# Prompt attention of a hybrid layer: scores and outputs in two passes instead of three

**Profiler page.** How to read it: one execution, slowest core, us unless ns; L and a number is a source line. 1 busy time by engine, 2 the same in 40 slices (tenths; PEclk the granted TensorE clock), 3 DMA queues, 4 the chain that set the end, 5 groups by cost and what they waited for, 6 DMA issues and landing times.

```text
span 815.9 us, 14392 instructions
## 1 busy us (share of the span) xinstructions
PE 792.6 (97%) x6130; PEld 780.5 (96%) x6130; DVE 473.9 (58%) x555; ACT 370.4 (45%) x423; POOL 96.0 (12%) x164
## 2 busy tenths in 40 slices
PE   8999999999998999999999999999999999999993
PEld 7899999999998989999999999999999999999993
DVE  6654354354455536687873347533773367677966
ACT  7444433433485344466552136422552145555542
POOL 1041041042061000010000200010001100100000
PEclk9999999999999999999999999999999999999997
DMA  6333231231222113967564875667574855925402
GB/s 229 118 98 119 71 94 55 87 92 52 92 69 76 53 53 104 270 181 173 177 207 130 188 199 171 170 176 182 169 197 123 206 184 165 210 72 164 116 1 110
DMA packets 32954, 110.19 MB, mean 135 GB/s; under 512 B 4480, under 2 KB 4480, under 8 KB 32896
## 3 DMA queue, kind: packets, MB, share of 16 engines
q1 hardware_dynamic: 24624, 84.72, 32.0%
q0 software_dynamic: 6016, 21.04, 14.2%
q10 hardware_dynamic: 2256, 3.60, 1.2%
HBM read 94.33 MB, written 4.52 MB: 121 GB/s over the span
## 4 chain that ended last, share of the span: by engine, by line
PE 88%; DVE 7%; ACT 2%; issue 2%; DMA 1%; SPq 0%; DVEq 0%; ACTq 0%
PE psum L1228 23%; PE psum L984 18%; PE psum L990 18%; PE psum L987 18%; PE psum L1037 3%; PE psum L965 2%; PE psum L967 2%; PE psum L966 2%; DVE w_lo L1324 1%; DMA raw<-w_tiles 1%; ACT w_hi L635 1%; DVE work L1348 1%; DVE xt L1750 1%; PE psum L1306 1%; DVE b_lo L1668 0%
## 5 line engine op out<-in xcount | busy, mean ns | idle before, releaser
L643 ACT ACTIVATE w_hi<-raw_more 128x1024 fp32r<-128x1024 f32 x84 | 88.7, 1056 | 136.6 <-PE psum L990 102.6
L984 PE MATMUL psum<-a_hi,w_hi 128*128 128x272 f32 x640 | 135.6, 293 | 2.7 <-DVE a_lo L1338 2.4
L990 PE MATMUL psum<-a_hi,w_lo 128*128 128x272 f32 x640 | 132.8, 289 | 0.0
L987 PE MATMUL psum<-a_lo,w_hi 128*128 128x272 f32 x640 | 132.5, 289 | 0.0
L984 PE MATMUL psum<-b_hi,w_hi 128*128 128x272 f32 x640 | 132.3, 288 | 0.0
L990 PE MATMUL psum<-b_hi,w_lo 128*128 128x272 f32 x640 | 132.2, 288 | 0.0
L987 PE MATMUL psum<-b_lo,w_hi 128*128 128x272 f32 x640 | 132.1, 288 | 0.0
L1332 DVE TENSOR_TENSOR w_lo<-raw_more,w_hi 128x1024 fp32r<-128x1024 f32 x84 | 102.4, 1223 | 36.9 <-ACT w_hi L643 36.6
L1228 PE MATMUL psum<-u_hi,w_hi 128*128 128x272 f32 x560 | 115.9, 288 | 1.1 <-issue 0.9
L1228 PE MATMUL psum<-u_hi,w_lo 128*128 128x272 f32 x560 | 115.7, 288 | 0.0
L1228 PE MATMUL psum<-u_lo,w_hi 128*128 128x272 f32 x560 | 115.5, 287 | 0.0
(11 more groups left out here) (192 smaller groups left out, 987.4 us busy)
## 6 DMA issues: line engine op xcount, KB each, us to landing
raw_more<-w_tiles SPq DMA_DIRECT2D x84, 512.0 KB, 4.3
raw<-w_tiles SPq DMA_DIRECT2D x67, 512.0 KB, 3.5
raw_more<-w_tiles POOLq DMA_DIRECT2D x16, 512.0 KB, 7.2
raw_more<-raw_more POOLq DMA_DIRECT2D x14, 512.0 KB, 8.4
xt<-x_t SPq DMA_DIRECT2D x8, 272.0 KB, 5.1
y_t<-xt SPq DMA_DIRECT2D x8, 272.0 KB, 2.1
raw<-w_tiles POOLq DMA_DIRECT2D x4, 512.0 KB, 7.9
raw_more<-raw POOLq DMA_DIRECT2D x3, 512.0 KB, 6.4
```

What stands on the lines that cost most here:

```text
L643: act.activation(w_hi[:, t % W_RING, :, :].rearrange("p k c -> p (k c)"), src, ACT.Copy)\
L984: pe.matmul(base[:, h, :], w_hi[:, s, wk, :], cols(hi, k, h * HALF, (h + 1) * HALF), start=(opens and q == 0), stop=False, skip_group_chec ...
L987: pe.matmul(base[:, h, :], w_hi[:, s, wk, :], cols(lo, k, h * HALF, (h + 1) * HALF), start=False, stop=False, skip_group_check=True)
L990: mm = pe.matmul(base[:, h, :], w_lo[:, s, wk, :], cols(hi, k, h * HALF, (h + 1) * HALF), start=False, stop=(closes and q == len(ks) - 1), ...
```

**Timings so far.**

- time, median of 3 runs: 817.32 us (816.03 to 822.58)
- the profiled execution's own time: 817.61 us
- its span: 815.9 us
- PE busy: 792.6 us, 97%
- DVE busy: 473.9 us, 58%
- ACT busy: 370.4 us, 45%
- POOL busy: 96.0 us, 12%
- chain that ended last: PE 88%, DVE 7%, ACT 2%, issue 2%, DMA 1%
- mean granted TensorE clock: 0.99 of full speed

**Task.**

```python
def stick_breaking_block(q, k, v, q_pos, k_pos):
    z = jnp.einsum('bqhd,bkhd->bhqk', q, k) * (SB_HEAD_DIM ** -0.5)      # "scores"
    causal = k_pos[None, :] < q_pos[:, None]
    log_not = jnp.where(causal, jax.nn.log_sigmoid(-z), 0.0)
    suffix = lax.cumsum(log_not, axis=3, reverse=True) - log_not         # "sums"
    a = jnp.where(causal, jnp.exp(jax.nn.log_sigmoid(z) + suffix), 0.0)
    return jnp.einsum('bhqk,bkhd->bqhd', a, v)                           # "outputs"
...
xn = rms_norm(x, g_mix)
u, q, k, v, gates = split(xn @ w_in)
x = x + (gate_a * (y_pool @ w_pool_up) + gate_b * (y_sb @ w_sb_up)) @ w_out
x = x + square(relu(rms_norm(x, g_mlp) @ w_up)) @ w_down
x = x + sigmoid(rms_norm(x, g_ple) @ w_ple_gate) * (p @ w_ple_proj)
```

**Patch.** The scores of a head take two passes. The first has 128 rows: the high part of k for this head in its own 64 rows and the low part in the other 64, against the high part of q, which is copied into both halves. The second has the head's own 64 rows: high part of k by low part of q. The outputs take two passes of 128 rows with the same weights: high and low parts of v stand side by side in the 128 columns, against the high and then the low part of the probabilities, so that the two halves of the rows of the result have to be added. ScalarE makes the high parts of q and k by head, in 64 rows each. VectorE makes the copy of q's high part and the low parts by head, and adds the halves of the outputs. Some low and high parts change places in the two buffers.

```diff
--- before.py
+++ after.py
@@ -307,22 +307,37 @@
         flat = psum[:, 4:7, :].rearrange("p a c -> p (a c)")
         z_ps = flat[:, 0:Z_COLS]
         o_ps = psum[:, 7, :]
+        o_heads = o_ps.rearrange("p (b h d) -> p b h d", b=QB, d=DH)
 
         zs_ps = psum[:, 4, :]
         zs2_ps = psum[0:DEC, 5, 0:ZS]
         os_ps = psum[:, 6, 0:ZS]
 
 
-        QOF, KOF, VOF, SOF, GOF = 0, TOK, 2 * TOK, 2 * TOK + SEQ, KT * TOK - GROUPS * P
-        MOF = SOF + Z_COLS
-        assert MOF + TOK <= GOF
+
+
+
+        GOF = KT * TOK - GROUPS * P
+        SOF = GOF - Z_COLS
+        QOF, QLO, VOF = 0, 2 * SEQ, 3 * SEQ
+        KOF, MOF = 0, 2 * TOK
+        assert VOF + 2 * QB * P <= SOF and 2 * SEQ <= MOF and MOF + 2 * TOK <= SOF
+        v_parts = b_hi[:, VOF:VOF + 2 * QB * P].rearrange("p (b n d) -> p b n d", b=QB, d=DH)
+        V_HI, V_LO = slice(0, 4, 3), slice(1, 3)
+
+        def rows_of(hh):
+            return slice(DH * hh, DH * hh + DH)
 
         gates_flat = gates[:, :, :].rearrange("p k t -> p (k t)")
         window = [gates_flat[:, 2 * KT * TOK - n * PADW:][:, 0:PADW] for n in (1, 2)]
 
         def mean_part(part, g):
 
-            return mean0[part][:, :] if g == 0 else (b_hi, b_lo)[part][:, (MOF, QOF, KOF)[g - 1]:][:, 0:TOK]
+            if g == 0:
+                return mean0[part][:, :]
+            if g == 1:
+                return b_lo[:, MOF + part * TOK:MOF + (part + 1) * TOK]
+            return (b_hi, b_lo)[part][:, (g - 2) * TOK:(g - 1) * TOK]
 
         work_s = work[:, 0:2 * ZS]
         work_s2 = work[0:DEC, 2 * ZS:3 * ZS]
@@ -410,6 +425,7 @@
         phi_done = sem("phi_done")
         plo_done = sem("plo_done")
         o_done = sem("o_done")
+        y_part = sem("y_part")
         y_done = sem("y_done")
         mean_done = sem("mean_done")
         mhi_done = sem("mhi_done")
@@ -743,10 +759,16 @@
                 if not first:
                     split(AHEAD + 0, i, S1_PER, 0)
                 act.wait_ge(taken, 1 + i * S1_PER)
-                act.activation(b_hi[:, QOF:QOF + TOK], ev[:, 0, 0:TOK], ACT.Copy).then_inc(qkhi_done, 1)
+                for hh in range(2):
+                    r = rows_of(hh)
+                    act.activation(b_hi[r, QOF + hh * SEQ:QOF + (hh + 1) * SEQ], ev[r, 0, 0:SEQ], ACT.Copy)\
+                       .then_inc(qkhi_done, 1)
                 split(AHEAD + 1, i, S1_PER, 1)
                 act.wait_ge(taken, 2 + i * S1_PER)
-                act.activation(b_hi[:, KOF:KOF + TOK], ev[:, 1, 0:TOK], ACT.Copy).then_inc(qkhi_done, 1)
+                for hh in range(2):
+                    r = rows_of(hh)
+                    act.activation(b_lo[r, KOF + hh * SEQ:KOF + (hh + 1) * SEQ], ev[r, 1, 0:SEQ], ACT.Copy)\
+                       .then_inc(qkhi_done, 1)
                 act.dma_start(k_t[i, :, :], ev[:, 1, 0:TOK]).then_inc(kv_out[0], 16)
                 if not first:
                     prob(1, i - 1)
@@ -759,7 +781,7 @@
                 act.wait_ge(taken, 3 + i * S1_PER)
                 act.dma_start(v_t[i, :, :], ev[:, 2, 0:TOK]).then_inc(kv_out[1], 16)
                 act.wait_ge(vt_done, i + 1)
-                act.activation(b_hi[:, VOF:VOF + SEQ], o_ps, ACT.Copy).then_inc(vhi_done, 1)
+                act.activation(v_parts[:, :, V_HI, :], o_heads, ACT.Copy).then_inc(vhi_done, 1)
                 split(AHEAD + 4, i, S1_PER, 4)
                 if last:
 
@@ -1014,15 +1036,15 @@
                 return mm
 
             def scores(hh, i):
-                r = slice(DH * hh, DH * hh + DH)
-                if hh == 0:
-                    pe.wait_ge(qklo_done, 2 * i + 2)
+                r = rows_of(hh)
+                pe.wait_ge(qklo_done, 6 * i + 5 + hh)
                 for b in range(QB):
                     z = z_ps[:, Z_OFF[b]:Z_OFF[b] + Z_LEN[b]]
-                    keys = slice(KOF + P * b, KOF + P * (b + 1))
-                    qs = slice(QOF + P * b, QOF + SEQ)
-
-                    mm = product(z, b_hi[r, keys], b_lo[r, keys], b_hi[r, qs], b_lo[r, qs], b != 3, b != 1)
+                    keys = slice(KOF + hh * SEQ + P * b, KOF + hh * SEQ + P * (b + 1))
+                    both = slice(QOF + hh * SEQ + P * b, QOF + (hh + 1) * SEQ)
+                    pe.matmul(z, b_lo[:, keys], b_hi[:, both], start=(b != 3), stop=False, skip_group_check=True)
+                    mm = pe.matmul(z, b_lo[r, keys], b_hi[r, QLO + P * b:QLO + SEQ], start=False, stop=(b != 1),
+                                   skip_group_check=True)
                 mm.then_inc(z_done, 1)
 
             def sums(hh, i):
@@ -1046,10 +1068,12 @@
                 else:
                     pe.wait_ge(y_done, g)
                 for b in range(QB):
-                    vs = slice(VOF + P * b, VOF + P * (b + 1))
+                    vs = slice(VOF + P * (2 * b + hh), VOF + P * (2 * b + hh + 1))
                     ps = slice(SOF + Z_OFF[b], SOF + Z_OFF[b] + Z_LEN[b])
-                    mm = product(o_ps[:, P * b:SEQ], b_hi[:, vs], b_lo[:, vs], b_hi[:, ps], b_lo[:, ps],
-                                 b == 0, b == QB - 1)
+                    pe.matmul(o_ps[:, P * b:SEQ], b_hi[:, vs], b_hi[:, ps], start=(b == 0), stop=False,
+                              skip_group_check=True)
+                    mm = pe.matmul(o_ps[:, P * b:SEQ], b_hi[:, vs], b_lo[:, ps], start=False, stop=(b == QB - 1),
+                                   skip_group_check=True)
                 mm.then_inc(o_done, 1)
 
             def v_rows(i):
@@ -1412,9 +1436,11 @@
                                   ALU.subtract).then_inc(plo_done, 1)
 
             def head_out(hh, i):
-                r = slice(DH * hh, DH * hh + DH)
+                r = rows_of(hh)
                 dve.wait_ge(o_done, 2 * i + hh + 1)
-                dve.tensor_copy(ysb[r, i, 0:SEQ], o_ps[r, :]).then_inc(y_done, 1)
+                dve.tensor_copy(ysb[r, i, 0:SEQ], o_ps[rows_of(1 - hh), :]).then_inc(y_part, 1)
+                dve.wait_ge(y_part, 2 * i + hh + 1)
+                dve.tensor_tensor(ysb[r, i, 0:SEQ], o_ps[r, :], ysb[r, i, 0:SEQ], ALU.add).then_inc(y_done, 1)
 
             def gate(jj, i):
                 j = 4 + jj
@@ -1449,18 +1475,23 @@
                 for h in range(2):
                     r = slice(DH * h, DH * (h + 1))
                     dve.tensor_copy(qbd[r, i, DEC * h:DEC * (h + 1)], q[r, SEQ:TOK])
-                dve.wait_ge(qkhi_done, 2 * i + 1)
-                dve.tensor_tensor(b_lo[:, QOF:QOF + TOK], q, b_hi[:, QOF:QOF + TOK], ALU.subtract)\
-                   .then_inc(qklo_done, 1)
+                for hh in range(2):
+                    r, twice = rows_of(hh), slice(QOF + hh * SEQ, QOF + (hh + 1) * SEQ)
+                    dve.wait_ge(qkhi_done, 4 * i + 1 + hh)
+                    dve.tensor_copy(b_hi[rows_of(1 - hh), twice], b_hi[r, twice]).then_inc(qklo_done, 1)
+                    dve.tensor_tensor(b_hi[r, QLO:QLO + SEQ], q[r, 0:SEQ], b_hi[r, twice], ALU.subtract)\
+                       .then_inc(qklo_done, 1)
                 split(AHEAD + 1, i, S1_PER)
                 if not first:
                     dve.wait_ge(kv_out[0], 16 * i)
                 normed(1, k, i, S1_PER, pair_result(1, i)).then_inc(taken, 1)
                 dve.wait_ge(taken, 2 + i * S1_PER)
                 dve.tensor_copy(kst[:, i, :], k[:, SEQ:TOK])
-                dve.wait_ge(qkhi_done, 2 * i + 2)
-                dve.tensor_tensor(b_lo[:, KOF:KOF + TOK], k, b_hi[:, KOF:KOF + TOK], ALU.subtract)\
-                   .then_inc(qklo_done, 1)
+                for hh in range(2):
+                    r, keys = rows_of(hh), slice(KOF + hh * SEQ, KOF + (hh + 1) * SEQ)
+                    dve.wait_ge(qkhi_done, 4 * i + 3 + hh)
+                    dve.tensor_tensor(b_lo[rows_of(1 - hh), keys], k[r, 0:SEQ], b_lo[r, keys], ALU.subtract)\
+                       .then_inc(qklo_done, 1)
                 split(AHEAD + 2, i, S1_PER)
                 if not first:
                     prob_lo(1, i - 1)
@@ -1486,7 +1517,7 @@
                     split(AHEAD + 3)
                 stick_lo(0, i)
                 dve.wait_ge(vhi_done, i + 1)
-                dve.tensor_tensor(b_lo[:, VOF:VOF + SEQ], o_ps, b_hi[:, VOF:VOF + SEQ], ALU.subtract)\
+                dve.tensor_tensor(v_parts[:, :, V_LO, :], o_heads, v_parts[:, :, V_HI, :], ALU.subtract)\
                    .then_inc(vlo_done, 1)
                 split(AHEAD + 4, i, S1_PER)
                 gate(0, i)
```

**After the run.** Slower: a run takes 0.65% more time than it did.

| kernel | median us | ratio to before | mean span | mean granted clock | span x clock |
|---|---|---|---|---|---|
| before (31 runs) | 817.49 | | 816.0 | 0.9914 | 809.0 |
| changed (20 runs) | 823.45 | 1.0065 (1.0053 to 1.0077) | 821.6 | 0.9880 | 811.8 |

What follows compares the result with a forecast made beforehand. The prediction took TensorE to bound the kernel where the change acts. From 817.3 us, less 9.6 for passes, plus 10.6 for height changes and 2.6 for VectorE, it summed to 820.9 us and predicted 820.5 us, range 811 to 827.

Steps and rivals of the forecast that it cites:

- the balance of passes and changes of height: Score and output stages on TensorE: 9.6 us saved by dropped passes against 10.6 us added by changes of weight height.
- VectorE's chain: First pair, ahead of the first scores: extra 64-row operations for q and k at 0.69 us each add 2.6 us.
- Sixteen passes at 0.60 us, 9.6 us: Eight score and eight output stages: one of three TensorE passes dropped in each, 0.60 us apiece, saving 9.6 us.
- A change of height at 0.22 us, 48 more, 10.6 us: Score stages: switching between 128-row and 64-row weights costs 0.22 us, eight times a stage instead of two, adding 10.6 us.
- The second operation per head output is hidden: Head outputs: VectorE's added second operation for each adds no time to the sum.

**Why the prediction held, and which of its steps missed.**

The forecast was 820.5 us, no change beyond 1%, slightly slower; its sum gave 820.9 us. Measured were 823.45 us against 817.56 us before, ratio 1.0065. The direction came out, and the main mechanism with it; that the time is as near as 3 us is partly luck, since the terms priced too high (1.9 us in the balance of passes and changes of height, 0.5 us in VectorE's chain) stood against two that were missing (1.3 us and 2.9 us).

**Main cause.** The gain of the dropped passes was real and was spent again inside the same change, by alternating weights of 128 and 64 rows; what is left over is VectorE's longer work, which TensorE waits for in two places (3.4 us more), and the half clock (2.9 us more). With the same matmuls ordered by height the changed kernel took 813.92 us, 9.5 us less than in the order of the change and 0.54% less than before. With the second pass of the scores 128 rows high as well (which adds a product that doesn't belong in them), no change of height was left in the scores and it took 810.71 us. The outputs' part of the change, which never changes height, made the kernel before faster by itself: 814.59 us.

**Sixteen passes at 0.60 us, 9.6 us: held.** With the outputs' part alone an output stage went from 1.95 to 1.31 us. A score stage would have gained nearly as much, 0.54 us: without any change of height it took 1.26 us, against the 1.80 us for three passes that the prediction worked with. Together that is 9.4 us.

**A change of height at 0.22 us, 48 more, 10.6 us: right mechanism, a little too dear.** Measured by taking away six per stage it is 0.195 us (2.67 to 1.50 us), 9.4 us for 48. That this goes with the height was an inference from only two kinds of spots in the kernel before; the run with the second pass 128 rows high makes it shown. The Trainium skill, TensorEngine Tiling (Array Packing), Key Properties, says that changing the tiling mode, not just the tile, drains TensorE; this case's timeline agrees: at a change the weight load, which otherwise starts under the matmul before it, stands idle first and starts together with its own matmul. The idle time ahead of the load is 0.24 us at the two changes shown (PEld is the load) and 0.19 us at the next two, behind shorter matmuls:

```profile
99.79 0.18 PEld L1046 LDWEIGHTS psum<-b_hi,b_lo 64*128 64x128 f32 x1 [0.24 <-issue]
99.79 0.49 PE L1046 MATMUL psum<-b_hi,b_lo 64*128 64x512 f32 x1
100.21 0.19 PEld L1045 LDWEIGHTS psum<-b_hi,b_lo 128*128 128x128 f32 x1 [0.24 <-issue]
100.21 0.44 PE L1045 MATMUL psum<-b_hi,b_lo 128*128 128x384 f32 x1
```

The balance of passes and changes was forecast as a loss of 1.0 us. It was a small gain: outputs and scores of a head together took 3.89 us instead of 4.00 us, 0.9 us over eight heads. The two terms as measured, 9.4 and 9.4 us, would give none; that the stages gain 0.1 us a head goes with the two changes that the kernel before already had: they were dearer than 0.195 us each would say (0.25 us inside the score stage, 2.05 against the estimated 1.80 us, and 0.09 us at the end of the outputs, 1.31 against 1.22 us), the two left in the ordered scores cheaper (0.24 us together, 1.50 against 1.26 us).

**VectorE's chain in the first pair, 2.6 us: right place, 0.5 us too much.** TensorE's wait ahead of the first scores grew from 1.6 to 3.7 us, 2.1 us. The prediction priced every new 64-row operation at the 0.69 us of a copy out of PSUM. The copy of q's high part lies in SBUF on both sides and took 0.42 us:

```profile
29.34 0.42 DVE L1481 CAST b_hi<-b_hi 64x512 fp32r<-64x512 f32 x1 [0.30 <-ACT b_hi L764]
29.80 0.68 DVE L1482 TENSOR_TENSOR b_hi<-ev,b_hi 64x512 fp32r<-64x512 f32 x1
```

**What the wait does to the clock: missing.** The sum took a wait for no more than its length. TensorE came out of it at 0.50 of its clock (1.2 instead of 2.4 GHz) and stayed there for about 10.2 us, where the kernel before had about 3.4 us; in the traces that is 3.4 us on top of the wait's own 2.1. Filling the wait with 16 small matmuls kept the clock at 1.00 from 36 to 49 us and brought the time to 820.60 us with the changes of height and VectorE's work in place. Shortening the wait by 1.4 us brought it to 820.12 us. Over all runs the changed kernel lost 2.9 us more to the clock than the kernel before (9.9 against 7.0 us). The Trainium skill, TensorE: Matmul & The Clock Gate, Part 1 (The HAM clock gate), has the same two levels, 1.2 GHz as the default and 2.4 GHz released by activity; the rows of this case agree in having 0.50 and 1.00 and mixtures of the two in a window.

**The second operation per head output is hidden: true for seven heads, false for the last.** There VectorE is the later engine. Its timeline in the changed kernel, from the last head's outputs (which end at 287.85 us) to the copy of the sample's values:

```profile
287.65 1.22 DVE L1348 TENSOR_TENSOR w_lo<-raw,w_hi 128x1024 fp32r<-128x1024 f32 x1
288.90 0.68 DVE L1441 COPY ysb<-psum 64x512 f32<-64x512 f32 x1
289.62 0.69 DVE L1443 TENSOR_TENSOR ysb<-psum,ysb 64x512 f32<-64x512 f32 x1
292.30 2.29 DVE L1561 TENSOR_TENSOR a_lo<-ysb,a_hi 128x2048 fp32r<-128x2048 f32 x1 [1.98 <-ACT a_hi L823]
294.62 0.68 DVE L1583 COPY work<-psum 32x512 f32<-32x512 f32 x1
```

VectorE is still in a weight split when the outputs end, so TensorE's 0.64 us there gain nothing, and the added operation puts 0.7 us on the rest. TensorE waits 1.5 us for the last row, 1.3 us more than before. With the outputs' part of the change alone the same 1.5 us appear; with that copy in the changed kernel moved ahead of the low parts of the heads the wait is gone and the time is 821.18 us.

**The account.** At full clock: 2.1 us for the first wait, 1.3 us for the late one, 0.9 us gained in the eight heads, together 2.5 us; the means of span x clock show 2.7 us. The clock adds 2.9 us. Open stays what sets the length of a slow stretch; the wait alone doesn't. In one traced execution each, the same wait of 1.6 us was followed by 3.4 us at half clock before and 6.8 us with the outputs' part alone, and the same wait of 3.7 us by 10.2 us in the changed kernel, 6.8 us with the scores ordered by height and 3.4 us with both score passes 128 rows high. That looks as if the alternating scores drew the stretch out, but over ten runs the kernel ordered by height lost as much to the clock as the changed one (9.9 us), so it isn't shown. The clock also varies from run to run, with means of 0.985 to 0.991 in the changed kernel.

**What to carry to other kernels.**

Count the changes between weights of 128 and of 64 rows before trading passes for them: at about 0.2 us each, three score passes of equal height over short blocks were cheaper than two of alternating height (2.05 against 2.67 us a stage), and grouping the passes by height turned a loss of 0.65% into a gain of 0.54%. Price a new wait of a busy TensorE at more than its length, since the clock may fall behind it; a few unneeded matmuls in the wait, or work of the awaited engine put behind the awaited result, took back about 3 us each. Where a stage gets shorter on the engine that bounds the kernel, look at which engine is the later one at the end of the last such stage, for there the second operation that was hidden everywhere else is paid.

**What the runs showed of the hardware.**

- A change between weights of 128 and 64 rows cost 0.195 us, as the mean of both directions. Passes of 64 rows are not slower by themselves: among its equals a matmul of 512 columns takes 0.23 us from start to start with 64 rows (126.27 to 126.50 us in the kernel before) and with 128 rows (124.47 to 124.70 us with the second pass made 128 rows high).
- TensorE's wait ahead of the first scores was followed by a stretch at half clock in seven of eight traces; the eighth is the one where it was filled. A wait of 3.7 us was followed by 10.2 us in two kernels, 6.8 us in a third and 3.4 us in a fourth, one of 2.3 us by 6.8 us, one of 1.6 us by 3.4 us in one kernel and 6.8 us in another. In four of the seven the clock fell 0.6 to 2.0 us after TensorE had begun again, in the middle of full work.
- A wait of 1.6 to 1.7 us that ends at about 13 us wasn't followed by a fall in any of seven traces; one of 2.2 us at the same place, in the kernel with the filled wait, was, for 3.4 us.
- Over the last 9 us of the kernel, where TensorE has no matmul, the granted clock is 0.50 and costs nothing.
- A VectorE copy of 64x512 within SBUF took 0.42 us, one from PSUM 0.68 us.
